# Eight-core decoder step: gate projection in column groups, sample eighths in pairs of row groups, one product of ones per head

### What is the reference?

```python
def gla_mixer(u, S0, w_in, w_a2, b_a, norm_w, w_o):
    proj = u @ w_in                       # q 512 | k 512 | v 1024 | r 1024 | a_low 16
    ...
    log_a = log_sigmoid((a_low @ w_a2 + b_a)) / 16.0
    o, S = gla_recurrence(q, k, v, log_a, S0)      # S_t = diag(a_t) S_{t-1} + k_t^T v_t, o_t = q_t S_t
    o = o * rsqrt(mean(o * o, axis=-1) + EPS)      # per head, 256 values
    o = o * norm_w * silu(r)
    return o @ w_o, S
```

### What was edited?

`alow` now takes 32 columns of a padded weight tile and writes chunk k to rows 32 (k mod 4) of the bank, so four partial sums stand side by side; all 128 rows are evacuated, and `gate` contracts over all 128 rows, with the weights repeated in each group and zeros between. The bias moves from a row of ones to the bias operand of the exponential on ScalarE. The sample eighths come in the order 0, 2, 4, 6, 1, 3, 5, 7 and are issued two at a time, on two groups of 32 rows and into two banks; their additions, decays and stores are steps of their own (`ex`). VectorE adds the two halves of a head's squares, and `mid` has one product of ones. `ORDER` is a new string throughout; it keeps the same numbers of steps apart from those of S, which are 96 in place of 64, and the first gate weights are loaded after 15 pooling steps.

```diff
@@ -22,6 +22,8 @@
 SAMPLE = 4
+EIGHTHS = (0, 2, 4, 6, 1, 3, 5, 7)
+AT_ONCE = 2
 HALVES = [[0, 1, 4], [2, 3]]
@@ -31,7 +33,8 @@
 V_GNW = 88
-NVEC = 104
+V_BA = 104
+NVEC = 112
 C_ID = 0
@@ -477,8 +479,10 @@
             for e in range(8):
-                yield Step("e", u=u, k=e, n=8 * u.sn + e, takes=[(("e", 8 * u.sn + e), ("sa", 8 * u.sn + e + 1))],
-                           gives=[("e", 8 * u.sn + e)])
+                n = 8 * u.sn + e
+                if e % AT_ONCE == 0:
+                    yield Step("e", u=u, k=e, n=n, takes=[(("e", n + i), ("sa", n + i + 1)) for i in range(AT_ONCE)])
+                yield Step("ex", u=u, k=e, n=n, gives=[("e", n)])
 
@@ -650,9 +653,9 @@
-        AL = sb("AL", [32, HMAX], BF16)
-        WA = sb("WA", [17, 512], BF16)
-        WAL = sb("WAL", [128, 8, 16], BF16)
+        AL = sb("AL", [128, HMAX], BF16)
+        WA = sb("WA", [128, 512], BF16)
+        WAL = sb("WAL", [128, 144], BF16)
@@ -900,18 +903,19 @@
                 b, = take(st)
-                pe.wait_ge(S["w_gate"], 48 * (st.l // 2 + 1))
+                pe.wait_ge(S["w_gate"], 80 * (st.l // 2 + 1))
                 at = K.mix_norm[st.l, st.t]
...
                     pe.wait_ge(S["apN"], at + k + 1)
-                    ins = pe.matmul(b[0:16, 0:n], WAL[:, k, :], hT[:, k, t0:t0 + n], start=(k == 0), stop=(k == NCH - 1))
+                    group = b[k % 4 * 32:k % 4 * 32 + 32, 0:n]
+                    ins = pe.matmul(group, WAL[:, 16 * k:16 * k + 32], hT[:, k, t0:t0 + n], start=(k < 4), stop=(k >= 4))
                 ins.then_inc(S["al"], 1)
...
             def gate(u, b):
-                pe.wait_ge(S["w_gate"], 48 * (u.j + 1))
+                pe.wait_ge(S["w_gate"], 80 * (u.j + 1))
                 pe.wait_ge(S["ald"], K.mix_norm[u.l, u.t] // 8 + 1)
-                pe.matmul(b[:, 0:u.w], WA[0:17, u.h * 128:(u.h + 1) * 128],
-                          AL[0:17, HCOL[u.t]:HCOL[u.t] + u.w]).then_inc(S["g1"], 1)
+                pe.matmul(b[:, 0:u.w], WA[:, u.h * 128:(u.h + 1) * 128],
+                          AL[:, HCOL[u.t]:HCOL[u.t] + u.w]).then_inc(S["g1"], 1)
 
@@ -1013,10 +1017,8 @@
                     pe.wait_ge(S["init"], 2)
-                    for c in range(2):
-                        pe.wait_ge(S["og"], 2 * u.n + c + 1)
-                        ins = pe.matmul(b[-1][:, 0:u.w], onesb[:, :], og[:, c, 0:u.w], start=(c == 0), stop=(c == 1))
-                    ins.then_inc(S["tm"], 1)
+                    pe.wait_ge(S["oa"], u.n + 1)
+                    pe.matmul(b[-1][:, 0:u.w], onesb[:, :], og[:, 0, 0:u.w]).then_inc(S["tm"], 1)
 
@@ -1031,12 +1033,14 @@
             def eighth(st):
-                u, q = st.u, st.k // 2
-                b, = take(st)
+                u = st.u
+                b = take(st)
                 pe.wait_ge(S["trd"], u.n + 1)
                 pe.wait_ge(S["vmd"], u.sn + 1)
-                pe.matmul(b[:, :], khs[32 * q:32 * q + 32, :],
-                          vm[32 * q:32 * q + 32, (st.k % 2) * 2:(st.k % 2) * 2 + 2, :]).then_inc(S["ef"], 1)
+                for i in range(AT_ONCE):
+                    e = EIGHTHS[st.k + i]
+                    rows = slice(32 * (e // 2), 32 * (e // 2) + 32)
+                    pe.matmul(b[i][:, :], khs[rows, :], vm[rows, (e % 2) * 2:(e % 2) * 2 + 2, :]).then_inc(S["ef"], 1)
 
@@ -1153,17 +1157,17 @@
                 n = STS[st.t][1]
-                act.wait_ge(S["init"], 3)
                 act.wait_ge(S["g1"], K.al_free[st.n])
                 act.wait_ge(S["al"], st.n + 1)
-                act.activation(AL[0:16, HCOL[st.t]:HCOL[st.t] + n], psum[st.banks[0]][0:16, 0:n], AF.Copy).then_inc(S["ald"], 1)
+                act.activation(AL[:, HCOL[st.t]:HCOL[st.t] + n], psum[st.banks[0]][:, 0:n], AF.Copy).then_inc(S["ald"], 1)
 
...
                 act.wait_ge(S["kd"], u.n)
+                act.wait_ge(S["init"], 8)
                 act.wait_ge(S["g1"], u.n + 1)
-                act.activation(e1[:, 0:u.w], b[:, 0:u.w], AF.Exp, scale=-1.0).then_inc(S["ge"], 1)
+                act.activation(e1[:, 0:u.w], b[:, 0:u.w], AF.Exp, bias=vcol(V_BA, u.j * 4 + u.h), scale=-1.0).then_inc(S["ge"], 1)
 
@@ -1257,11 +1261,11 @@
 
-            def eighth(st):
-                u, Sf = st.u, S0f[st.k % 3]
+            def state_decay(st):
+                Sf = S0f[st.k % 3]
                 act.wait_ge(S["sa"], st.n + 1)
                 for i in range(2):
-                    x = 2 * st.k + i
+                    x = 2 * EIGHTHS[st.k] + i
                     act.activation(Sf[:, i, :], Sf[:, i, :], AF.Copy, scale=ecs[:, x:x + 1]).then_inc(S["ss"], 1)
@@ -1311,11 +1315,12 @@
-            dve.memset(AL[:, :], 1.0).then_inc(S["init"], 1)
+            dve.memset(WA[:, :], 0.0).then_inc(S["init"], 1)
+            dve.memset(WAL[:, 128:144], 0.0).then_inc(S["init"], 1)
...
-            for at, n in ((V_GNW, 16), (V_PSC, 2), (V_PSC + 8, 2)):
-                half = vecs[:, at:at + n]
-                dve.tensor_single_scalar(half, half, 0.5, ALU.mult).then_inc(S["init"], 1)
+            for at, n, by in ((V_GNW, 16, 0.5), (V_PSC, 2, 0.5), (V_PSC + 8, 2, 0.5), (V_BA, 8, -1.0)):
+                part = vecs[:, at:at + n]
+                dve.tensor_single_scalar(part, part, by, ALU.mult).then_inc(S["init"], 1)
@@ -1512,9 +1517,15 @@
 
+            def mid(st):
+                u = st.u
+                if u:
+                    dve.wait_ge(S["og"], 2 * u.n + 2)
+                    dve.tensor_tensor(og[:, 0, 0:u.w], og[:, 0, 0:u.w], og[:, 1, 0:u.w], ALU.add).then_inc(S["oa"], 1)
+
             def gated(st):
                 u = st.u
-                dve.wait_ge(S["init"], 4)
+                dve.wait_ge(S["init"], 5)
                 for c in range(2):
@@ -1532,10 +1543,14 @@
             def eighth(st):
+                for i, bank in enumerate(st.banks):
+                    open_bank["e", st.n + i] = psum[bank]
+
+            def state_add(st):
                 u, b = st.u, st.k % 3
...
                 dve.wait_ge(S["ef"], st.n + 1)
-                dve.tensor_tensor(S0f[b], S0f[b], psum[st.banks[0]][:, :].rearrange("p (b n) -> p b n", b=2),
+                dve.tensor_tensor(S0f[b], S0f[b], open_bank["e", st.n][:, :].rearrange("p (b n) -> p b n", b=2),
                                   ALU.add).then_inc(S["sa"], 1)
@@ -1637,12 +1652,12 @@
                 j = st.l // 2
-                pool.wait_ge(S["init"], 3)
+                pool.wait_ge(S["init"], 4)
                 pool.wait_ge(S["al"], 5 * j)
                 pool.wait_ge(S["g1"], 20 * j)
-                pool.dma_start(WAL[:, :, :], w_in[j].rearrange("(k p) n -> p k n", p=128)[:, :, 3072:3088]).then_inc(S["w_gate"], 16)
-                pool.dma_start(WA[0:16, :], w_a2[j]).then_inc(S["w_gate"], 16)
-                pool.dma_start(WA[16:17, :], b_a[j:j + 1, :]).then_inc(S["w_gate"], 16)
+                pool.dma_start(WAL[:, 0:128].rearrange("p (k n) -> p k n", k=8), w_in[j].rearrange("(k p) n -> p k n", p=128)[:, :, 3072:3088]).then_inc(S["w_gate"], 16)
+                for group in range(4):
+                    pool.dma_start(WA[32 * group:32 * group + 16, :], w_a2[j]).then_inc(S["w_gate"], 16)
 
@@ -1709,17 +1724,19 @@
                         sp.wait_ge(S["o_ngp%d" % i], 32 * u.j)
-                sp.dma_start(S0f[b], sg_in[u.j][2 * e:2 * e + 2, u.h].rearrange("b d v -> d b v")).then_inc(S["s0f%d" % b], 16)
+                at = 2 * EIGHTHS[e]
+                sp.dma_start(S0f[b], sg_in[u.j][at:at + 2, u.h].rearrange("b d v -> d b v")).then_inc(S["s0f%d" % b], 16)
 
...
 
-            def eighth(st):
+            def state_out(st):
                 u, e = st.u, st.k
+                at = 2 * EIGHTHS[e]
                 sp.wait_ge(S["ss"], 2 * st.n + 2)
-                sp.dma_start(ngs[u.j][2 * e:2 * e + 2, u.h].rearrange("b d v -> d b v"), S0f[e % 3]).then_inc(S["o_ngs%d" % (e % 3)], 16)
+                sp.dma_start(ngs[u.j][at:at + 2, u.h].rearrange("b d v -> d b v"), S0f[e % 3]).then_inc(S["o_ngs%d" % (e % 3)], 16)
                 if e + 3 < 8:
...
```

More of the change, by code:

```diff
@@ L45 @@
 ORDER = """
[L46 to L80, removed]
@@ L81 @@
-F3 B3 F14 S F8 B F O B F3 B O F2 O F3 O F5 O2 F2 B F5 O2 F2 O F2 O F2 O F4 O B F O F O F3 O2 F2 O F
-B O F O F2 O F3 O F7 O F6 O F5 O F O3 F O F8 O F2 O6 F O F4 O F O2 F4 O F9 O2 F3 O F O F O F27 O F2
-O F5 O F O F12 O F3 O F6 O F4 O F O F7 O F2 O F2 O2 F3 O F O3 F2 O4 F O7 F3 O F2 O22
+O15 N O53 F O3 F O F O F4 O2 F2 O2 F O F2 O4 F O F O F O2 F O5 F2 O3 F2 O3 F3 O F O2 F O3 F2 O3 F O3
+F O3 F O3 F O3 F2 O3 F O3 F O F O6 F2 O F O F5 O2 F5 O F5 O F4 O F3 O F O F5 O2 F4 O2 F O F6 O F6 O
+F6 O F O2 F7 O F4 O2 F5 O2 F3 O F6 O F4 O F7 O F2 O F O F3 O F3 O F3 O F2 O F5 O F O F3 O3 F5 O F O
@@ new lines @@
+F5 O F O3 F4 O F4 O F4 O2 F7 O F3 O N O F N F N F2 N F N F2 N O N2 F2 O F3 N2 F2 P N F N2 P F N P2
+F3 P F P N2 F P F2 N P F2 N F3 P N3 F N F2 B P F N P F P2 N P2 F N F6 B F N2 F2 B F P B P2 F2 B P3 F
```

(45 more changed lines are left out.)

### What did one profiled run look like?

The page is one execution under the profiler, slowest core; times in us unless marked ns, Lnnn a source line. Parts: engine busy times, 40 slices in busy tenths (PEclk is TensorE's granted clock), DMA queues, the critical chain, the costliest instruction groups (busy, mean ns, idle before and its releaser), DMA issues.

```text
span 2702.6 us, 39516 instructions; the slowest of 8 cores (2693.8 to 2702.6 us)
## 1 busy us (share of the span) xinstructions
PE 2660.9 (98%) x15780; PEld 1376.9 (51%) x15780; DVE 1632.2 (60%) x2801; ACT 1040.5 (38%) x1725; POOL 375.1 (14%) x479
## 2 busy tenths in 40 slices
PE   5999999999999999999999999999999999999998
PEld 3455555555455555544445555555554555555445
DVE  5865566656776666676375436656669666654334
ACT  5332253534564444223132124444455544432112
POOL 1121102111111111111111110111201111001110
PEclk9999999999999999999999999999999999999999
DMA  8495537877746555575547544777956846256663
GB/s 192 54 112 66 68 56 102 132 122 123 113 69 101 72 73 73 91 87 71 71 55 87 65 61 68 93 122 103 144 95 89 121 60 82 34 67 92 104 87 94
DMA packets 409619, 241.01 MB, mean 89 GB/s; under 512 B 44958, under 2 KB 398654, under 8 KB 409404
## 3 DMA queue, kind: packets, MB, share of 16 engines
q0 software_dynamic: 365936, 181.70, 54.4%
q1 hardware_dynamic: 43212, 56.56, 6.7%
q10 hardware_dynamic: 288, 0.22, 0.0%
HBM read 392.20 MB, written 28.83 MB: 156 GB/s over the span
## 4 chain that ended last, share of the span: by engine, by line
PE 96%; DMA 2%; DVE 1%; ACT 0%; issue 0%; POOL 0%; SPq 0%; DVEq 0%; POOLq 0%
PE ps L532 96%; PE ps L536 1%; DMA fslot<-ffn_w 1%; DMA hT<-xin 1%; DVE hT L552 0%; DVE arena L556 0%; DVE arena L552 0%; DVE xT L552 0%; DMA arena<-sg_in 0%; ACT hT L540 0%; ACT rstd L540 0%; DVE hT L544 0%; SPq L573 0%; POOL arena L573 0%; DVE arena L544 0%
## 5 line engine op out<-in xcount | busy, mean ns | idle before, releaser
L532 PE MATMUL ps<-hT,fslot 128*128 128x512 bf16 (+1 forms) x7040 | 1345.1, 348 | 4.7 <-DMA fslot<-ffn_w 2.7
L532 PEld LDWEIGHTS ps<-hT,fslot 128*128 128x128 bf16 x7040 | 628.3, 98 | 655.9 <-issue 11.3
L532 PE MATMUL ps<-gb,fslot 128*128 128x512 bf16 (+1 forms) x3376 | 650.6, 348 | 1.8 <-DMA fslot<-ffn_w 1.8
L540 ACT ACTIVATE fth<-ps 128x512 f32<-128x512 f32 (+1 forms) x440 | 232.7, 532 | 855.8 <-PE ps L532 812.7
L544 DVE TENSOR_TENSOR gb<-fth,ps 128x512 bf16<-128x512 f32 (+1 forms) x440 | 265.8, 606 | 387.9 <-PE ps L532 357.7
L573 POOL DMA_DIRECT2D fslot<-ffn_w x270 | 234.8, 871 | 1731.3 <-PE ps L532 1665.5
L532 PEld LDWEIGHTS ps<-gb,fslot 128*128 128x128 bf16 x3376 | 301.9, 98 | 312.1 <-issue 3.4
L544 DVE TENSOR_TENSOR xT<-ps,xT 128x512 f32<-128x512 f32 (+1 forms) x576 | 328.1, 606 | 118.6 <-PE ps L532 118.0
L540 ACT ACTIVATE arena<-arena 128x256 bf16<-128x256 f32 (+4 forms) x445 | 218.2, 514 | 291.5 <-DVE arena L552 117.2
L540 ACT ACTIVATE arena<-ps 128x512 f32<-128x512 f32 (+7 forms) x383 | 193.6, 528 | 282.0 <-PE ps L532 245.2
L532 PE MATMUL ps<-hT,gslot 128*128 128x512 bf16 (+1 forms) x1440 | 291.4, 347 | 1.5 <-DVE hT L544 1.5
(11 more groups left out here) (64 smaller groups left out, 1208.7 us busy)
## 6 DMA issues: line engine op xcount, KB each, us to landing
fslot<-ffn_w POOLq DMA_DIRECT2D x234, 512.0 KB, 7.5
gslot<-gla_w_in POOLq DMA_DIRECT2D x32, 512.0 KB, 7.8
arena<-sg_in SPq DMA_DIRECT2D x64, 256.0 KB, 3.8
ngs<-arena SPq DMA_DIRECT2D x64, 256.0 KB, 3.7
fslot<-ffn_w POOLq DMA_DIRECT2D x36, 384.0 KB, 6.4
y<-arena SPq DMA_DIRECT2D x17, 512.0 KB, 3.3
gslot<-gla_w_in POOLq DMA_DIRECT2D x32, 256.0 KB, 5.6
gslot<-gla_w_o POOLq DMA_DIRECT2D x16, 512.0 KB, 8.1
```

The lines of the kernel that those rows point to most:

```text
L532: return self._fused(self.e.matmul(out, lhsT, rhs, start=start, stop=stop))
L540: return self._fused(self.e.activation(out, in_, func, bias=bias, scale=scale))
```

### What were the times without the change?

| | before |
|---|---|
| time, median of 3 | 2705.95 us (lowest 2705.68) |
| profiled execution's own time | 2704.19 us |
| its span, slowest core | 2702.6 us |
| TensorE (PE) busy | 2660.9 us, 98% |
| VectorE (DVE) busy | 1632.2 us, 60% |
| ScalarE (ACT) busy | 1040.5 us, 38% |
| GpSimd (POOL) busy | 375.1 us, 14% |
| chain of waits that ended last | PE 96%, DMA 2%, DVE 1% |
| granted TensorE clock, mean | 0.996 |

### What did the forecast say?

TensorE, busy for 98% of the span, was taken to set the time. Savings of 9.5, 7.6, 13 and 7.3 us made 37 us; with 2 us taken back for new waits, 2671 us was forecast, range 2658 to 2685.

### Did it help?

Change in run time: -1.1%.

The kernel took 2676.9 us against 2706.0 us before: 0.989 of the time before, 95% interval 0.987 to 0.991. (All medians here leave out executions in which the cores of one die ran at a lower clock, whatever the kernel; for the changed kernel three remain, 2676.5 to 2678.8 us.) The forecast was 2671 us, with a range of 2658 to 2685.

A forecast was written before the change was run, and what follows sets the result against it.

The forecast's parts named there:

- Column groups: Chunks of the gate projection: four products side by side, 1.92 us down to about 0.75 for 8 wide tiles; 9.5 us saved.
- Gate product without changeover: Gate product over 128 rows: no changeover of TensorE, 40 x 0.19 = 7.6 us saved.
- Sample eighths: 64 eighths at 0.43 us become 32 pairs: 13 us saved side by side (0.45 each), 7 us one after the other.
- One product of ones for two: Sum of a head's squares: one product of ones dropped per unit, 32 x 0.216 + 8 x 0.054 = 7.3 us saved.
- Two microseconds were set aside for new waits: Allowance against the 37 us gain: new waits would take 2 us back.
- The condition: TensorE's queue: a microsecond taken off it is one off the span, as long as the new order keeps operands early.
- the strongest way to the other side: Longer chain to the gating and a pair's second bank make TensorE wait 1.1 us in each of 40 units: 2712 us.
- additions on an engine 60% busy: VectorE's 40 new adds, between ScalarE's squares and the product of ones, cost only where the order leaves no slack.

### Why was the prediction right, and where its terms were not?

The kernel became 1.1% faster (ratio 0.989, 0.987 to 0.991), and 1.3% was forecast; 2676.9 us lies inside the range of 2658 to 2685. The main cause is the one forecast: TensorE is busy for 98% of the span, its queue is what sets the end, and the change takes work and changeovers off that queue, 34.0 us of busy time (2660.9 to 2626.9). Undone one at a time, the parts give the time back: the chunks of the gate projection in one column group instead of four, 12.6 us; the gate product on 32 rows instead of 128 besides, 6.4 us; the squares summed by two products of ones again, 8.8 us; a pair's products on the same rows instead of different ones, 2.0 us, which is within noise. But the sum hid two errors that offset each other: it put the gain 6 us too low and the losses 11 us too low. That the total came within 6 us is partly luck.

**The gain on the queue was put at 37 us; the pitches (the distance from the start of one product to the start of the next) say 43.** The terms:
- Column groups (the eight chunks of the gate projection four by four side by side): 9.5 forecast. A wide tile went from 1.83 to 0.55 us and a narrow one from 0.55 to 0.23, 10.9 us; with the groups undone the kernel took 12.6 us more. Right, a little low.
- Gate product without changeover: 7.6 forecast from 0.32 us behind a 17-row product. 40 products at 0.10 us ahead and 0.10 behind make 7.9; with the product put on 32 rows, in a kernel with one column group, 6.4 us came back. Right. That the shape, not the wait for its rows, was the cause was a guess then, and that run showed it. The Trainium skill, "TensorEngine Tiling (Array Packing)", section "Key Properties", says that a change of tiling mode drains TensorE; by that rule each way in and out costs something, and the trace agrees with 0.10 us for each.
- Sample eighths: 13 forecast, from 32 pairs that each pay a changeover. This is the term that was mis-sized. The order puts two pairs together 11 times, and four products then take the 0.33 us of one, so TensorE turns to the eighths 21 times: 56 visits with one product at 0.41, three with two at 0.63 and one with two at 0.42 before, 25.4 us, became 8.8 us, a gain of 16.6. The steps of the new order were there to be read, and were not. No run put the eighths back one by one; this term rests on the pitches.
- One product of ones for two: 7.3 forecast, 8.8 us measured when undone.

**Two microseconds were set aside for new waits; about 13 were taken, the clock's share included.** TensorE's waits between 160 and 2400 us rose from 2.6 to about 10.5 us on the slowest core. At two places the outputs follow their states too closely and wait two or three times, mostly 0.4 to 0.8 us each, for a chain of VectorE and ScalarE. The granted clock fell to half for 3.4 us, 1.7 us a time, three times on the slowest core, where no core of the kernel before shows a drop between the start-up and the last 20 us. Only one of the three stands behind such waits for states; the other two stand behind waits for weights (3.6 us near 150 us, 1.7 us near 1422 us) that the kernel before has too, 2.8 and 1.8 us long, without a drop. Why the clock fell there now was not found. 43 - 8 - 5 leaves 30, against 27.7 us by which the slowest core's span fell; the last 2 us were not traced to a cause. Nor is the account of the queue closed: 43 less the clock's 5 is 38, and TensorE's busy time fell by 34.0. On core 1, which had no drop, the span fell by 34.9 us (2694.4 to 2659.5) and the waits rose by 4.9 (1.2 to 6.1); there 3 of the 43 us are missing.

**The condition was the real risk.** That a microsecond off the queue is one off the span "as long as the new order keeps operands early" was stated, and priced only as the strongest way to the other side: TensorE waiting 1.1 us in each of 40 units, 2712 us. With all parts under the old order the kernel took 2718.0 us, ratio 1.003 (0.999 to 1.006), and waited 28.7 us for VectorE, 28.4 of them ahead of the product of ones; with the addition on VectorE taken out, still under the old order, 2689.3 us. So what was forecast there exists: 24 waits, 1.2 us on average, the longest 3.8. The forecast was right that additions on an engine 60% busy cost only where the order leaves no slack. The order of before has none, the new one has just enough. The addition itself takes 0.41 us; in the old order it stood in VectorE's queue behind an addition to the residual that was itself waiting for TensorE. Under the new order the single product of ones wins 8.8 us; under the old one it loses 28.7. The order as such carries little: with two products of ones in both, the new order took 2685.7 us and the old one 2689.3.

That the waits for the states come from the new order, not from the addition, is shown: with two products of ones and no addition they stay at 3 us. That moving these outputs back would cure them is not shown: with two steps of outputs four places later the kernel took 2684.3 us, 7.4 more than the change. One place lost 1.4 us of waits and gained 1.9 right behind; the other move hit outputs that had not waited, and cost 3.9 us of waiting and a stretch at half clock on every core.

### What carries over to other kernels?

On a TensorE that is 98% busy, count the changeovers: a lone product of 32 rows, or a row of products of 16 columns, among full ones cost 0.2 us here besides its columns, so pad it to the full shape or put several on different rows or columns together. A product saved by an operation on another engine is worth its pitch only where that operation is done before TensorE needs the result; here a 0.41 us addition made the kernel 28.7 us slower where it stood behind a residual addition in its queue, and cost nothing that shows once the order made room. When a fixed order is changed along with the work, compare the waits of TensorE in the middle of the span, and look for half-clock stretches behind each new one.

### What did the runs show of the hardware?

- Products on other rows overtake. With two products on rows 0 to 31 and then two on rows 32 to 63 in the queue, all four took 0.54 us, two slots and the changeover, and started in twos (453.92 and 453.92, 454.14 and 454.15 us). The trace does not say which two started first. But two products on the same rows, with nothing beside them, started 0.23 us apart each of the ten times; so one of the first two to start was on the other rows, and it did not wait for the second in the queue, which waited for its rows. The Trainium skill, "TensorE: Matmul & The Clock Gate", section "The mechanism" of its part on packing, holds that matmuls stay strictly in program order; by that four would have taken three slots, about 0.75 us. The measurement decides: here, on different rows, they did not.
- The clock falls behind short waits. Near 2100 us the three waits for the states (0.4, 0.8 and 0.8 us within 3 us) stand on seven of the eight cores, and four fell to half clock (1.2 GHz). Core 6 fell, for 3.4 us, with one more wait of 0.2 us; core 5 did not, with two more of 1.3 and 0.4 us. What tells the two apart was not found. After one wait of 3.9 us, in the kernel with outputs four places later, all eight cores fell.
- The cores of one execution split in two: 2659.5 to 2662.6 us for four of them and 2672.1 to 2674.9 for the others. The slower ones wait for a weight load near 150 us (3.6 us on core 3), all have a drop of the clock behind it, and set the measured time. The kernel before splits in the same way, 2693.8 to 2694.4 us and 2701.1 to 2702.6, with no drop: the change left the slow half with less of the gain than the fast half.
